# Expert blocks of 96 rows with stationary gate and up weights, in a float32 two-block network

**Profiler page.** One profiled execution on the slowest core, in us unless ns is written; L12 is line 12 of the kernel. 1 busy time (PEld: TensorE's weight loads), 2 busy tenths in 40 slices (PEclk: granted clock), 3 DMA queues, 4 the chain that ended last, 5 costly groups with the idle time before them and its releaser, 6 DMA issues. The chain is left out here.

```text
span 3342.4 us, 42689 instructions
## 1 busy us (share of the span) xinstructions
PE 3178.5 (95%) x16744; PEld 2378.8 (71%) x16744; DVE 1549.5 (46%) x2793; ACT 857.1 (26%) x1910; POOL 923.6 (28%) x577
## 2 busy tenths in 40 slices
PE   8999999999999999999999899999979999999998
PEld 7857788864444686688887544447767688888886
DVE  4575522431111465747775211124587543655552
ACT  3363222121111254523341211112412222211100
POOL 4214234310000340221002200013255453343352
PEclk9999999999999999999999999999989899999999
DMA  4361122248888422021333488972200312122221
GB/s 157 109 238 51 51 101 76 76 161 289 321 327 324 151 76 93 33 78 70 116 147 140 178 322 324 328 295 110 98 30 31 125 58 96 51 76 101 76 101 51
DMA packets 54219, 470.96 MB, mean 141 GB/s; under 512 B 5888, under 2 KB 10368, under 8 KB 30592
## 3 DMA queue, kind: packets, MB, share of 16 engines
q1 hardware_dynamic: 29040, 379.00, 31.5%
q0 software_dynamic: 21136, 78.39, 6.0%
q10 hardware_dynamic: 3840, 10.75, 0.9%
HBM read 506.65 MB, written 63.18 MB: 170 GB/s over the span
## 5 line engine op out<-in xcount | busy, mean ns | idle before, releaser
L678 PE MATMUL bank<-B,ring 128*128 128x256 f32 x5072 | 1120.7, 382 | 30.3 <-PEq L1455 9.2
L678 PEld LDWEIGHTS bank<-B,ring 128*128 128x128 f32 x5072 | 970.1, 192 | 171.6 <-issue 40.8
L662 POOL TENSOR_TENSOR ring<-ring 128x1024 f32<-128x1024 f32 (+1 forms) x68 | 163.5, 2404 | 1090.3 <-DMA ring<-in_w_static 543.9
L828 ACT ACTIVATE B<-bank 128x256 f32<-128x256 f32 x512 | 194.3, 383 | 1020.4 <-PE bank L678 1008.5
L2136 PE MATMUL bank<-ring,B 128*128 128x512 f32 x960 | 419.1, 595 | 0.6 <-issue 0.6
L678 PE MATMUL bank<-XT,ring 128*128 128x256 f32 x1472 | 336.6, 383 | 19.0 <-DMA ring<-in_w_static 10.1
L2136 PEld LDWEIGHTS bank<-ring,B 128*128 128x128 f32 x960 | 180.5, 190 | 218.8 <-issue 218.3
L678 PEld LDWEIGHTS bank<-XT,ring 128*128 128x128 f32 x1472 | 281.9, 192 | 60.6 <-issue 12.4
L2211 DVE TENSOR_TENSOR B<-B,bank 128x512 f32<-128x512 f32 x46 | 31.6, 687 | 468.6 <-PE bank L2136 406.9
L2155 PE MATMUL bank<-ring,B 128*128 128x512 f32 x512 | 226.5, 595 | 4.0 <-ACT B L2194 2.5
L791 DVE TENSOR_TENSOR B<-bank,B 128x256 f32<-128x256 f32 x136 | 55.8, 422 | 291.0 <-PE bank L678 290.3
(11 more groups left out here) (538 smaller groups left out, 4090.8 us busy)
## 6 DMA issues: line engine op xcount, KB each, us to landing
ring<-in_w_expert SPq DMA_DIRECT2D x96, 2048.0 KB, 9.3
ring<-in_w_static SPq DMA_DIRECT2D x78, 2048.0 KB, 8.0
B<-in_w_expert SPq DMA_DIRECT2D x42, 2048.0 KB
slots_y<-B POOLq DMA_DIRECT2D x52, 512.0 KB, 27.6
B<-slots_x POOLq DMA_DIRECT2D x44, 512.0 KB
slots_x<-B POOLq DMA_DIRECT2D x23, 512.0 KB, 16.1
ring<-s_tables SPq DMA_DIRECT2D x4, 2048.0 KB, 9.1
s_tables<-tmp POOLq DMA_DIRECT2D x8, 512.0 KB, 4.0
```

Source lines behind the costliest of these rows:

```text
L662: pool.tensor_tensor(s(0), w(1, 0), w(1, 1), ALU.add).then_inc(made.up(), 1)
L678: ins = pe.matmul(out, left, right, start=start and k == 0, stop=k == count - 1, skip_group_check=not start)
L828: return lambda act, p, h, i, src: act.activation(dest(p, h, i), src, ACT.Copy)
```

**Timings so far.**

| | us |
|---|---|
| median of 3 runs | 3346.08 (3344.51 to 3350.14) |
| span of the profiled execution | 3342.4 |
| TensorE busy in it | 3178.5 (95%) |
| VectorE busy | 1549.5 (46%) |
| ScalarE busy | 857.1 (26%) |
| mean granted TensorE clock | 0.982 |

**Reference program.**

```python
logits = (x2d @ w_router) + router_bias
scores = softmax(logits)
grouped = scores.reshape(T, N_GROUPS, EXPERTS_PER_GROUP)
g_idx = argmax(max(grouped, axis=-1), axis=-1)
in_group = take_along_axis(grouped, g_idx[:, None, None], axis=1)[:, 0]
top_vals, top_idx = lax.top_k(in_group, TOP_K)                 # TOP_K = 2
experts = g_idx[:, None] * EXPERTS_PER_GROUP + top_idx
weights = top_vals / sum(top_vals)
...
def expert_block(args):
    xblk, e = args
    h = jax.nn.silu(xblk @ w_gate[e]) * (xblk @ w_up[e])
    return h @ w_down[e]
...
y = yb.reshape(P, D) * buf_gate[:, None]
return segment_sum(y, buf_tok, num_segments=T + 1)[:T]
...
x = layer_norm(DEEPNORM_ALPHA * x + f, ln2_g[l], ln2_b[l])
```

**Change tried.** Blocks hold 96 rows (`EB`) instead of 128, and there are ten overflow blocks instead of seven (26 blocks instead of 23), spread over the order anew. Gate and up take their 128x128 weight tiles as the stationary operand and move the 96 turned tokens, with four column groups of 96 in a bank, so the result already has the feed-forward dimension on the partitions. The gated values go to the down product as they are: `turn_hidden` and ScalarE's copy of its result are gone. `signal` is a transpose of a 16x16 piece instead of a float32 product of 128x128 by 128x8.

```diff
+EB = 96
-N_OVER = (SEQ * 2) // P - 1
+N_OVER = (SEQ * 2 - 1) // EB
...
     order, placed = [], 0
     for n in range(E_N):
         order.append(n)
-        if n % 2 and n // 2 < N_OVER:
-            order.append(E_N + n // 2)
+        if 1 <= n < E_N - 1 and (n * N_OVER) // (E_N - 2) > placed:
+            order.append(E_N + placed)
+            placed += 1
...
-    hidT = [m.B[2][:, 4 + i, :].rearrange("p (a b) -> p a b", a=4) for i in range(2)]
...
     def signal(pe):
-        return pe.matmul(spare[:, 0:8], m.c("ident"), m.c("ident")[:, 0:8], start=True, stop=True)
+        return pe.transpose(spare[0:E_N, 0:E_N], m.c("ident")[0:E_N, 0:E_N], m.c("ident")[0:E_N, 0:E_N])
...
-                            ins = pe.transpose(bank[:, k * P:(k + 1) * P], xb[q % 2][:, c:c + P], m.c("ident"))
+                            ins = pe.transpose(bank[:, k * EB:(k + 1) * EB], xb[q % 2][:, c:c + P], m.c("ident")[0:EB, 0:EB])
...
-            def turn_hidden(q):
-                n = order[q]
-                pe.wait_ge(*m.tally("hidden_values").at(q + 1))
-                pe.wait_ge(*bk.vacant(("hT", l, q)))
-                bank = bk.bank(("hT", l, q))
-                with if_used(pe, n, used.get(n)):
-                    for k in range(4):
-                        ins = pe.transpose(bank[:, k * P:(k + 1) * P], hid[q % 2][:, k * P:(k + 1) * P], m.c("ident"))
...
     # gate_and_up
-                        for k in range(KT):
-                            ins = pe.matmul(bank[:, :], xbT[q % 2][:, k, :], slot[:, k, :], start=k == 0, stop=k == KT - 1)
+                        for f in range(4):
+                            for k in range(KT):
+                                ins = pe.matmul(bank[:, f * EB:(f + 1) * EB], slot[:, k, f * P:(f + 1) * P], xbT[q % 2][:, k, :],
+                                                start=k == 0, stop=k == KT - 1)
...
     # down
-                pe.wait_ge(*bk.read_done(("hT", l, q)))
+                pe.wait_ge(*m.tally("hidden_values").at(q + 1))
...
-                            ins = pe.matmul(bank[:, :], hidT[q % 2][:, k, :], slot[:, k, cols], start=k == 0, stop=k == 3)
+                            ins = pe.matmul(bank[0:EB, :], hid[q % 2][:, k * EB:(k + 1) * EB], slot[:, k, cols], start=k == 0, stop=k == 3)
...
     # ScalarE, each block
-                    act.wait_ge(*bk.made(("hT", l, o)))
-                    act.activation(hidT[o % 2], bank[:, :].rearrange("p (a b) -> p a b", a=4), ACT.Copy).then_inc(bk.free_sem(("hT", l, o)), 1)
...
-                act.activation(silu[q % 2], bank[:, :], ACT.Silu).then_inc(bk.free_sem(("g", l, q)), 1)
+                act.activation(silu[q % 2], bank[:, 0:4 * EB], ACT.Silu).then_inc(bk.free_sem(("g", l, q)), 1)
...
     # VectorE, each block
-                ins = dve.tensor_tensor(hid[q % 2], silu[q % 2], bank[:, :], ALU.mult)
+                ins = dve.tensor_tensor(hid[q % 2], silu[q % 2], bank[:, 0:4 * EB], ALU.mult)
```

More of the change, by code:

```diff
@@ L83, in constants @@
     small[:, 17:21] = 4 - np.arange(4)
-    small[:, 24:24 + N_OVER] = np.arange(N_OVER) * P
-    small[:, 48:64] = np.arange(E_N) * P
+    small[:, 32:32 + N_OVER] = np.arange(N_OVER) * EB
+    small[:, 48:64] = np.arange(E_N) * EB
     small[:, 21] = np.where(i % 64 < 32, -1.0, 1.0)
@@ L92 @@
 LAYER_EPS, CHANNEL_EPS, ROW_EPS = slice(22, 23), slice(23, 24), slice(31, 32)
-OVER_START, HOME_SLOT = slice(24, 24 + N_OVER), slice(48, 64)
+OVER_START, HOME_SLOT = slice(32, 32 + N_OVER), slice(48, 64)
 class Columns:
@@ L160, in block_order @@
 def block_order():
-    order = []
+    order, placed = [], 0
     for n in range(E_N):
         order.append(n)
-        if n % 2 and n // 2 < N_OVER:
-            order.append(E_N + n // 2)
+        if 1 <= n < E_N - 1 and (n * N_OVER) // (E_N - 2) > placed:
+            order.append(E_N + placed)
+            placed += 1
+    assert placed == N_OVER
     return order
@@ L1038, in _ @@
                 for n in range(N_BLOCKS):
-                    pool.dma_start(m.dram["slots_x"][n * P:(n + 1) * P, :], m.B[5][:, 0:2, :]).then_inc(m.pool_dma, 16)
+                    pool.dma_start(m.dram["slots_x"][n * EB:(n + 1) * EB, :], m.B[5][0:EB, 0:2, :]).then_inc(m.pool_dma, 16)
                     m.pool_n += 16
                 for n in range(E_N - 1, N_BLOCKS):
-                    pool.dma_start(m.dram["slots_y"][n * P:(n + 1) * P, :], m.B[5][:, 0:2, :]).then_inc(m.pool_dma, 16)
+                    pool.dma_start(m.dram["slots_y"][n * EB:(n + 1) * EB, :], m.B[5][0:EB, 0:2, :]).then_inc(m.pool_dma, 16)
                     m.pool_n += 16
@@ L1627, in norm_and_route @@
     router_gain, router_shift, logitT = area(KT, E_N), area(E_N), area(SEQ)
[L1628 to L1631, removed]
+    places, picked = area(EB), area(TT, EB)
+    last_rank, last_weight, other_weight, last_picked = area(TT), area(TT), area(TT), area(TT, EB)
+    last_spread = m.B[2][0:EB, 6, :]
+    first_rows = m.B[1][:, 4:6, :].rearrange("p a b -> p (a b)")[:, 0:8 * EB].rearrange("p (a b) -> p a b", a=8)
     xtok = m.XT[:, :, :].rearrange("p (t a) b -> p t (a b)", t=TT)
@@ L1723, in _ @@
                     for q in range(TT):
-                        ins = pe.matmul(bank[:, k * P:(k + 1) * P], xtok[:, q, d], picked[:, q, :], start=q == 0, stop=q == TT - 1)
+                        ins = pe.matmul(bank[:, k * EB:(k + 1) * EB], xtok[:, q, d], picked[:, q, :], start=q == 0, stop=q == TT - 1)
                 ins.then_inc(bk.full_sem(("xbT", l, 0, i)), 1)
@@ L1733, in _ @@
                 bank = bk.bank((what, l, 0))
-                for k in range(KT):
-                    ins = pe.matmul(bank[:, :], first_rows[:, k, :], slot[:, k, :], start=k == 0, stop=k == KT - 1)
+                for f in range(4):
+                    for k in range(KT):
+                        ins = pe.matmul(bank[:, f * EB:(f + 1) * EB], slot[:, k, f * P:(f + 1) * P], first_rows[:, k, :],
+                                        start=k == 0, stop=k == KT - 1)
                 ins.then_inc(bk.full_sem((what, l, 0)), 1)
@@ L1741, in _ @@
             for q in range(TT):
-                ins = pe.transpose(bk.bank(("spread", l))[:, q * P:(q + 1) * P], last_picked[:, q, :], m.c("ident"))
+                ins = pe.transpose(bk.bank(("spread", l))[0:EB, q * P:(q + 1) * P], last_picked[:, q, :], m.c("ident"))
             ins.then_inc(bk.full_sem(("spread", l)), 1)
@@ L1766, in _ @@
                 act.wait_ge(*bk.made(("xbT", l, 0, i)))
-                act.activation(first_rows[:, 4 * i:4 * i + 4, :], bk.bank(("xbT", l, 0, i))[:, :].rearrange("p (a b) -> p a b", a=4),
+                act.activation(first_rows[:, 4 * i:4 * i + 4, :], bk.bank(("xbT", l, 0, i))[:, 0:4 * EB].rearrange("p (a b) -> p a b", a=4),
                                ACT.Copy).then_inc(bk.free_sem(("xbT", l, 0, i)), 1)
             act.wait_ge(*bk.made(("spread", l)))
-            act.activation(last_spread, bk.bank(("spread", l))[:, :], ACT.Copy).then_inc(bk.free_sem(("spread", l)), 1)
+            act.activation(last_spread, bk.bank(("spread", l))[0:EB, :], ACT.Copy).then_inc(bk.free_sem(("spread", l)), 1)
         @block.gpsimd
@@ L1788, in _ @@
             pool.wait_ge(m.pool_dma, m.pool_n)
-            pool.dma_start(m.B[1][:, 2:4, :].rearrange("p a b -> p (a b)"), m.dram["slots_x"][P:2 * P, :]).then_inc(m.x_in.of(0), 16)
+            pool.dma_start(m.B[1][0:EB, 2:4, :].rearrange("p a b -> p (a b)"), m.dram["slots_x"][EB:2 * EB, :]).then_inc(m.x_in.of(0), 16)
         @block.vector
@@ L1798, in _ @@
             dve.memset(in_front[:, 0, :], 0.0)
-            dve.tensor_tensor_scan(places, m.c("ones"), m.c("ones"), -1.0, ALU.mult, ALU.add).then_inc(m.tally("places").up(), 1)
+            dve.tensor_tensor_scan(places, m.c("ones")[:, 0:EB], m.c("ones")[:, 0:EB], -1.0, ALU.mult, ALU.add).then_inc(m.tally("places").up(), 1)
             dve.wait_ge(*bk.made(("mean", l)))
@@ L1883, in _ @@
             dve.tensor_tensor(rank, in_front, bk.bank(("rank", l))[:, 0:TT * E_N].rearrange("p (t e) -> p t e", t=TT), ALU.add).then_inc(bk.free_sem(("rank", l)), 1)
-            dve.tensor_scalar(cnt, cnt, 63.5, 1.0 / P, ALU.add, ALU.mult).then_inc(step.up(), 1)
+            dve.tensor_scalar(cnt, cnt, (EB - 1) / 2, 1.0 / EB, ALU.add, ALU.mult).then_inc(step.up(), 1)
             dve.wait_ge(*bk.read_done(("rank", l)))
@@ L1893, in _ @@
             dve.wait_ge(*m.tally("dve_step").last())
-            dve.tensor_scalar(over, over, float(P), None, ALU.mult).then_inc(m.tally("dve_step").up(), 1)
+            dve.tensor_scalar(over, over, float(EB), None, ALU.mult).then_inc(m.tally("dve_step").up(), 1)
             dve.wait_ge(*m.tally("dve_step").last())
@@ L1899, in _ @@
             dve.wait_ge(*m.tally("dve_step").last())
-            dve.scalar_tensor_tensor(oshift, oshift, float((E_N - 1) * P), m.small[:, HOME_SLOT], ALU.add, ALU.subtract).then_inc(m.tally("dve_step").up(), 1)
```

(40 more changed lines are left out.)

**After the run.** The kernel now needs 1.4% more time.

The changed kernel takes 3393.44 us (median, 3389.33 to 3395.43) beside 3346.5 us for the kernel before: ratio 1.0143, 95% interval 1.0131 to 1.0155. It is slower by some 47 us, where 38 us less had been forecast.

What follows compares the result with a forecast made beforehand. The prediction took the kernel to be bound by TensorE where the change acts; its terms summed to -44 us, some was taken off for sequencer time, giving 3308 us, range 3288 to 3372.

Steps and rivals of the forecast that it cites:

- idle blocks: TensorE's signals: 196 instructions in 25.4 us become 120 one-pass ones of 16x16, some 8 us, so 17 are saved.
- the code gets longer: Sequencer time: some of the summed gain of 44 us was taken off because the code grows; no separate size stated.
- what goes away is a gain: On TensorE, the turn of gated values (19.9 us and 2.7 us idle) goes; cheaper signals save 17 us.
- the size of the savings: TensorE: gate and up lose about 5 us; turned values save 23, down waits 3, signals 17, row turns 6.
- the forecast's sum: All TensorE terms together: +5 - 23 - 3 - 17 - 6 = -44 us with no overflow block in use.
- the weight load holds the narrow products: Gate and up: 128-wide and 16-wide products both take 0.116 us, so moving fewer columns gains nothing.
- The other side that was named: Routing: three or four experts above 96 rows need overflow blocks, time about 3375 to 3395 us; slower given 0.34.

**Why the prediction was wrong.**

It forecast 3308 us, faster; the change took 3393.4 us beside 3346.5 us, 1.4% slower.

**The main cause.** Ten overflow blocks in place of seven, closer together and skipped by TensorE in every layer, cost 55 us in the new form. With seven blocks in the old places and all the rest of the change, the kernel took 3338.3 us, ratio 0.9977 to the kernel before, and so 55 us less than with ten. That code which never runs costs time is shown by shortening it: with the skipped gate and up products of overflow blocks cut to a quarter, the kernel took 3367.3 us, 26 us less, while the products that run stayed as they were.

**How it works.** With ten blocks among sixteen, idle overflow blocks stand in a home, idle, home, idle pattern at six places of each layer. There TensorE has only signals between the end of a home block's gate and up and the point where it needs ScalarE's copies for the idle block, and waits 1.2 us. Right behind it the new form has four times the instructions to skip (64 instead of 16 for each of gate and up, and as many weight loads), and between gate's signal and up's stands a gap of 0.2 to 3.0 us in which nothing visible holds TensorE. At one such place the wait of 1.20 and the gap of 1.65 us were followed by a lower granted clock (0.80), and the 16 down products took 8.57 us in place of 6.95; that happened behind half of the twelve places. With seven blocks the same long code stands behind 16 down products, and there is next to no gap (0.1 us ahead of all signals together; 2.0 us when the seven blocks have 128 rows) and no slow down product: queued work covers the skip. In the kernel before, with ten blocks put in and nothing else changed, the same order cost 0.67%, about 22 us; the other 33 us, about, need the ten blocks and the new form together. How much is the number of blocks and how much their order, no run tells. Moving the row turns ahead, so that the copies are covered, gave back only 12 us by itself (3381.9 us), since gaps of up to 3.3 us then stood ahead of up's signal; with the short code too, the kernel took 3356.7 us. The Trainium skill (Runtime: NRT & Kernel Launch, Instruction fetch mechanics) says that instructions are prefetched in sequence and that a taken branch whose target lies outside the window held makes the engine wait for a transfer of the target page. By that a shorter skip should leave that window less often, and the runs agree: 10.9 us of such gaps fell to 3.0, and the longest of them from 3.02 to 0.35 us. That the time is spent in fetching is not seen in any trace.

**The step that failed: idle blocks, and "the code gets longer".** The prediction looked at idle blocks only for their signals, which it counted as a saving (196 instructions down to 120). It had no term for what ten of them, closer together, leave uncovered on TensorE; number and order together cost 55 us. And it took off some 6 us (3346 - 44 = 3302, forecast 3308) for sequencer time without asking where it would be felt. It is felt at the uncovered skips: shortening the skipped code alone gave back 26 us.

**Step: what goes away is a gain.** The turned gated values (four turns) and the slow two-pass signals stood between the signal to ScalarE and the next gate product. They were cover for its copies. Without them even the kernel with seven blocks waits 7.2 us for ScalarE ahead of gate and up, where the kernel before waited for nothing there.

**Step: the size of the savings.** Even with seven blocks, where the cost of ten is absent, the gain was 0.23% (about 8 us) and not the 44 us of the forecast's sum. Two things were mis-sized. First, gate and up: the forecast took 14.1 us for a new block against 13.97 us for an old one. The old one, start to start, is 13.81 us and the new one 14.36 us (128 instructions at 0.112 us), and that is +17.6 us over 32 blocks, where +5 had been forecast; counted over the whole stage, where one first block took 16.4 us, it was +19.3 us. Secondly, busy time of short groups counts the modelled tail of the last instruction, which overlaps the next group. By the page the signals took 25.4 us and the turned gated values 19.9 us; start to start they took 17.4 and 16.7 us. The savings of signals, turned values with their wait, and row turns, forecast at 17, 23 and 6 us, are 10.3, 19.4 and 3.6 us with seven blocks; ten blocks leave 6.4 us of the first. The 3 us of waiting ahead of the down products were not saved either: with seven blocks 4.0 us stand there, as before.

**Step: the weight load holds the narrow products.** Right. With 96 and with 128 moving columns the 3840 instructions took 435.8 and 434.7 us, the same 0.113 us each, and weight loads were busy for 14.45 of 15.00 us of such products. The Trainium skill (TensorE: Matmul & The Clock Gate, LDWEIGHTS) makes the time of a weight load a matter of its columns; from its figure 128 columns are an estimated 128/1.2 = 107 ns. The trace shows 112 ns from one instruction to the next, a little more.

**The other side that was named.** The forecast saw the risk of slower in experts with 97 to 128 rows. There are none: 3840 instructions of gate and up are the 30 home blocks alone. The measured 3393 us lies inside the 3375 to 3395 us that had been named for three or four such experts, but that is a coincidence: it came about for another reason.

**What stays open.** The idle handover from routing into the expert stage is 21 us for both layers in every run of the new form with ten blocks, and 12.7 us before, 10.3 with seven (6.5 with seven of 128 rows); in the old form with ten blocks it was 10.45 us in one layer and 4.38 in the other. The order is bound up with it, since the first overflow block now stands behind the third home block, and one more transfer of weights is issued before the stage ends; but no run isolated it. The length of the skipped code does not make it: it was 20.9 us with the short code.

**What to carry to other kernels.**

Price an idle, skipped block too: count what it puts on the path (signals, the instructions to be jumped over, the wait that it uncovers), and look at what stands between each hand-off and its use once blocks come closer together or "useless" work goes. Before trading few wide products for many narrow ones, see whether the weight load already sets the pace, and multiply the instruction count into the code that is branched over. Take a saving from start-to-start times in the timeline; the busy time of short bursts overstates it.

**What the runs showed of the hardware.**

TensorE skipped code that is not run at a cost that depends on its length and on what stands in front of it. Where nothing but signals stood in front, the gap between the first and the second signal of a skipped pair was 0.21 to 0.35 us at twelve places with 16 product instructions (and as many weight loads) skipped between them, and 0.21 to 3.02 us at twelve places with 64, five of them over 1 us. With 64 between them and 16 down products in front, all 84 signals together had 0.1 us of idle time ahead of them, and 2.0 us in the run with blocks of 128 rows. Why the same length cost 0.2 us at one place and 3 us at another is open.

A short stretch with little but small transposes on TensorE was followed by the lower clock: after 1.20 us of waiting, a single signal and a gap of 1.65 us the mean granted clock was 0.80 over the stretch of 8 us that began 1.7 us later, and the down products took 1.6 us longer. It is not the gap's length alone. Behind 1.20 and 1.14 us they ran at full pace (6.87 us), while behind 1.20 and 0.21 us they took 8.57 us at one place and 6.87 us at another.
